# Expert weights in runs of 8 KB per partition, with strided transposes, in a hybrid encoder layer

**Profile.** How to read it: one execution, slowest core, us unless ns; L and a number is a source line. 1 busy time by engine, 2 the same in 40 slices (tenths; PEclk the granted TensorE clock), 3 DMA queues, 4 the chain that set the end, 5 groups by cost and what they waited for, 6 DMA issues and landing times. The chain is left out here.

```text
span 1871.2 us, 32601 instructions
## 1 busy us (share of the span) xinstructions
PE 1719.6 (92%) x10647; PEld 1531.3 (82%) x10648; DVE 1124.0 (60%) x1816; ACT 1089.9 (58%) x1720; POOL 361.3 (19%) x446
## 2 busy tenths in 40 slices
PE   6999995799999969999809999999999999999997
PEld 5999995698888868888608888888888888888886
DVE  4565653677777763233436776888748656554561
ACT  3577764777767751111125676888758666664561
POOL 1000001122222221000352222212122212222221
PEclk9999998899999969999859999999999999999999
DMA  8444344434444347555268987999969878776651
GB/s 283 170 164 191 154 160 144 147 138 149 146 145 146 127 149 225 185 191 202 102 164 276 340 288 251 365 370 364 361 202 315 274 257 291 226 249 215 197 172 28
DMA packets 174776, 398.69 MB, mean 213 GB/s; under 512 B 18104, under 2 KB 44176, under 8 KB 174704
## 3 DMA queue, kind: packets, MB, share of 16 engines
q1 hardware_dynamic: 157640, 355.00, 53.3%
q0 software_dynamic: 16960, 42.92, 9.4%
q10 hardware_dynamic: 120, 0.03, 0.0%
HBM read 311.59 MB, written 95.99 MB: 218 GB/s over the span
## 5 line engine op out<-in xcount | busy, mean ns | idle before, releaser
L2296 DVE TENSOR_TENSOR ring_w_lo<-ring_raw,ring_w_hi 128x1024 fp32r<-128x1024 f32 x380 | 444.9, 1220 | 120.7 <-ACT ring_w_hi L2246 120.7
L2246 ACT CAST ring_w_hi<-ring_raw 128x1024 fp32r<-128x1024 f32 x372 | 370.8, 1048 | 0.0
L2364 PE MATMUL moe_U_ps<-ring_w_hi,moe_x_hi 128*128 128x256 f32 x752 | 214.9, 286 | 0.0
L2368 PE MATMUL moe_U_ps<-ring_w_hi,moe_x_lo 128*128 128x256 f32 x752 | 211.6, 281 | 0.0
L2367 PE MATMUL moe_U_ps<-ring_w_lo,moe_x_hi 128*128 128x256 f32 x752 | 211.1, 281 | 0.0
L1340 PE MATMUL J_ps<-h_area,w_hi 128*128 128x256 f32 x512 | 153.2, 299 | 4.7 <-DVE h_area L906 3.4
L2364 PE MATMUL moe_G_ps<-ring_w_hi,moe_x_hi 128*128 128x512 f32 x376 | 149.6, 398 | 2.5 <-DVE moe_x_lo L2301 2.5
L2364 PE MATMUL moe_Y_ps<-ring_w_hi,moe_h_hi 128*128 128x512 f32 x376 | 151.7, 403 | 0.0
L2368 PE MATMUL moe_Y_ps<-ring_w_hi,moe_h_lo 128*128 128x512 f32 x376 | 149.6, 398 | 0.0
L2367 PE MATMUL moe_G_ps<-ring_w_lo,moe_x_hi 128*128 128x512 f32 x376 | 149.5, 397 | 0.0
L2368 PE MATMUL moe_G_ps<-ring_w_hi,moe_x_lo 128*128 128x512 f32 x376 | 149.4, 397 | 0.0
(11 more groups left out here) (313 smaller groups left out, 4186.7 us busy)
## 6 DMA issues: line engine op xcount, KB each, us to landing
ring_raw<-in_w_gate SPq DMA_DIRECT2D x64, 1024.0 KB, 7.4
ring_raw<-in_w_up SPq DMA_DIRECT2D x64, 1024.0 KB, 6.9
ring_raw<-in_w_down SPq DMA_DIRECT2D x64, 1024.0 KB, 8.6
x_in<-in_x SPq DMA_DIRECT2D x16, 512.0 KB, 3.9
s_h_hi<-h_area SPq DMA_DIRECT2D x16, 512.0 KB, 2.7
s_h_lo<-h_area SPq DMA_DIRECT2D x16, 512.0 KB, 3.6
h_area<-s_h_hi SPq DMA_DIRECT2D x16, 512.0 KB, 5.4
h_area<-s_h_lo SPq DMA_DIRECT2D x16, 512.0 KB, 6.2
```

The source lines that it names most:

```text
L2246: nc.scalar.copy(w_hi[:, n, :], raw[:, n, :]).then_inc(w_hi_ready, 1)
L2296: nc.vector.tensor_tensor(w_lo[:, n, :], raw[:, n, :], w_hi[:, n, :], ALU.subtract).then_inc(w_ready, 1)
L2364: leading = nc.tensor.matmul(out, hi, w_hi[:, slot, cols], start=first, stop=False)
L2368: return nc.tensor.matmul(out, lo, w_hi[:, slot, cols], start=False, stop=last)
```

**Timings so far.**

- median of 3 runs: 1870.98 us (1870.14 to 1871.87)
- profiled execution, own time: 1872.82 us
- profiled execution, span: 1871.2 us
- mean granted clock of TensorE: 0.961
- TensorE matmuls busy: 1719.6 us, 92%
- VectorE busy: 1124.0 us, 60%
- ScalarE busy: 1089.9 us, 58%
- hardware DMA queue q1: 157640 packets, 355.00 MB, 53.3% of the 16 engines

**Reference program.**

```python
def hierarchical_moe(xf, w_group, b_group, w_er, b_er, w_gate, w_up, w_down):
    ...   # top-1 group, top-2 experts in it, tokens sorted by expert into blocks
    def expert_block(args):
        xblk, e = args
        h = jax.nn.silu(xblk @ w_gate[e]) * (xblk @ w_up[e])
        return h @ w_down[e]
    yb = lax.map(expert_block, (xb, block_expert)).reshape(cap, D)
    y = jnp.zeros((T, D), jnp.float32).at[buf_tok].add(yb.astype(jnp.float32) * buf_w[:, None])
```

**Change tried.** A transfer of `w_gate` or `w_up` brings the same 512 rows as before into the same two slots, but partition p now gets rows 4p to 4p+3 of them, one run of 8 KB, where it got rows p, 128+p, 256+p and 384+p, in runs of 2 KB. A transfer of `w_down` gives partition p rows 2p and 2p+1 of its 256, one run of 8 KB in place of two of 4 KB. So that the contraction still pairs equal rows, the transpose of tokens for chunk c takes every fourth column of its block of 512, and that of the products every second column of its half of 256.

```diff
@@ load_pair @@
     if n < 2 * GP:
         rows = bass.ds(e * D + (n % GP) * 2 * P, 4 * P)
-        sp.dma_start(slots.rearrange("p k (a f) -> p (k a) f", a=2), io["w_gate" if n < GP else "w_up"][rows, :]
-                     .rearrange("(a p) f -> p a f", p=P)).then_inc(done, 16)
+        sp.dma_start(slots.rearrange("p k d -> p (k d)"), io["w_gate" if n < GP else "w_up"][rows, :]
+                     .rearrange("(p a) f -> p (a f)", p=P)).then_inc(done, 16)
     else:
         rows = bass.ds(e * FF + (n - 2 * GP) * P, 2 * P)
-        sp.dma_start(slots, io["w_down"][rows, :].rearrange("(k p) d -> p k d", p=P)).then_inc(done, 16)
+        sp.dma_start(slots.rearrange("p k d -> p (k d)"), io["w_down"][rows, :]
+                     .rearrange("(p k) d -> p (k d)", p=P)).then_inc(done, 16)
@@ transpose_x @@
                 for c in range(DC):
-                    last = nc.tensor.transpose(X_ps[:, c, :], x_rows[:, c * P:(c + 1) * P], ident[:, :])
+                    block, first = c // 4 * 4 * P, c % 4
+                    last = nc.tensor.transpose(X_ps[:, c, :], x_rows[:, block + first:block + 4 * P:4], ident[:, :])
@@ transpose_h @@
                         for f in range(2):
-                            f0 = half * HALF + f * P
-                            last = nc.tensor.transpose(H_ps[half][:, f, :], h_row[:, f0:f0 + P], ident[:, :])
+                            turned = h_row[:, half * HALF + f:(half + 1) * HALF:2]
+                            last = nc.tensor.transpose(H_ps[half][:, f, :], turned, ident[:, :])
```

**Forecast.** The prediction took TensorE to set the pace in the expert stage. Transfers off the path at 0 us and transpose steps at 0 us summed to 0, giving 1872 us, between 1867 and 1896.

**Outcome.** About level: a run takes 0.38% more time than it did.

The changed kernel takes 1876.89 us (median of 13 runs, 1874.13 to 1879.78) where the kernel before takes 1870.14 us in the same comparison (13 runs, 1867.87 to 1872.76): ratio 1.0038, 95% interval 1.0030 to 1.0045. It is 6.8 us slower. The time lies in the forecast range of 1867 to 1896, but not in the band within 0.2% that was called likeliest, and not at the forecast 1872.

The account below looks back on a forecast made before the run.

Parts of the forecast that it names:

- the band within 0.2%: Whole kernel: time stays within 0.2% of the kernel before, chance 0.58; faster had 0.08, slower 0.34.
- The transfers lie off the path: Weight transfers in the expert stage: fewer, longer packets, but no engine's wait names a weight transfer, so 0 us.
- Landings get a microsecond or two shorter: Weight transfers in the expert stage: each lands perhaps a microsecond or two sooner, none of it on the path.
- Longer packets may hold up gathers and accumulating stores, within the slack: Gathers and accumulating stores: longer packets may delay them, but their queue's owner has 4.5 us a tile to spare.
- The steps cost nothing, as the likelier case: TensorE's transpose weight loads, 376 at steps of 16 bytes and 188 of 8: no added time, 0 us.
- If a load reads at half rate, each transpose takes 0.11 us longer, 41 us in all: 376 token transposes: half-rate loads at 16-byte steps would give 1912 us; no chance of its own, slower overall 0.34.
- milder loss of 20 to 50 ns on each: Token transposes on TensorE: a smaller cost of the steps, 8 to 19 us in all; no chance of its own.

**Why the prediction was right on the transfers and missed on the transposes.**

**The main cause.** The kernel became 6.8 us slower because the transposes of tokens and products now load their stationary operand (the one that the weight load brings) from SBUF at steps of 16 and 8 bytes. Such a load takes 209 ns in place of 141, in a stage where TensorE sets the pace (busy 296.63 of 300 us between 1400 and 1700), and a tile takes 18.37 us in place of 18.20. The steps put alone into the kernel before, with its short transfers, gave the whole slowdown (1878.82 us, ratio 1.0045, interval 1.0030 to 1.0060); the long transfers alone gave none (1871.08 us, ratio 1.0004, interval 0.9994 to 1.0014). Over 46 tiles of the stage in the traces the steps alone added 8.01 us, the long transfers alone 0.07, and both together 8.05. Both transfers and transposes are needed for a correct kernel, so the change bought a thing worth nothing here with a thing that has a price.

**"The transfers lie off the path": right.** The forecast gave 0 us for them, since no wait of ScalarE, VectorE or TensorE named a weight transfer even where the DMA share was 1.02, between 1200 and 1300 us. A transfer of weights had about 19 us until its slots were needed and took 7.9 to 9.9 us. The only waits of these engines for expert weights in the whole trace are ScalarE's for the first expert's, ahead of the stage, 17.7 us before and 18.7 after. After the change a third of the packets moved the same bytes for 82.8% of the engines' time in place of 86.6% in that stretch, and nobody had waited for those 3.8 points: with the long transfers alone the time was that of before.

**"Landings get a microsecond or two shorter": not borne out, without effect.** Between 1200 and 1300 us `w_up` landed in 7.6 us for 7.9, `w_gate` in 10.1 for 9.2, and `w_down` in 10.8 for 9.9.

**"Longer packets may hold up gathers and accumulating stores, within the slack": right.** The stores landed in 11.8 us in place of 9.3 in the stretch from 1200 to 1300 us. The gathers landed in 9.8 us; the trace of before has no median for them, but in a kernel with its transfers they took 7.1. GpSimd had waited 4.5 us a tile for ScalarE's result; with the long transfers alone 1.0 us of that was left, and the time stood.

**"The steps cost nothing, as the likelier case": the step that failed.** The term of the sum was set to 0 without a reason given, and measured 7.8 us over the stage in the two traces, 6.8 us in the medians. It was wrong for the tokens: with the long transfers of `w_gate` and `w_up` and a step, of 16 bytes, in the token transposes alone the kernel took 1874.71 us and the stage 5.1 us more. By difference the other 2.7 us are those of the products at their step of 8 bytes, which the forecast priced nowhere. That the time still fell into the range of 1867 to 1896 is owed to the room that the range left for a cost of the steps, and not to the sum.

**"If a load reads at half rate, each transpose takes 0.11 us longer, 41 us in all": wrong in how a load's time reaches the path.** A load did become 68 ns longer, 48%. The path felt 0.10 us for eight transposes, 12 ns each. Loads overlap the matmuls and each other: eight loads that last 209 ns lie within 1.04 us, so one starts every 120 ns or so. Duration and spacing are two numbers, and only the spacing of a stream is on the path: 0.87 us over 8 was 109 ns, 0.97 over 8 is 121 ns. Why 68 ns come down to 12 is not shown; the record of the matmul behind each load also grew, from 272 to 283 ns. The "milder loss of 20 to 50 ns on each" was also above the measured 12.

The Trainium skill, "SBUF — State Buffer", in its note on cachelines, says that SBUF has 16-byte lines, that at least two hits per line are needed for full bandwidth, and that fp32 may be strided by 4 for free. This case does not bear that out for TensorE's weight loads: at a step of 2 (8 bytes, two elements in a line) a load took the same 209 ns as at a step of 4, neither was free, and a step of 8 (32 bytes), with one element in every second line, took 193 ns.

The Trainium skill, "TensorE: Matmul & The Clock Gate", section "Back-to-back issue gap", says that in a stream of loads and matmuls the spacing is set by both together, pipelined. The traces agree: loads 68 ns longer moved the spacing by 12 ns.

**What to carry to other kernels.**

Before making transfers finer or longer, look whether anyone waits for them: busy DMA engines with no wait on them are worth nothing, and what pays for their layout must then be free too. A layout moved from the DMA to an engine's access pattern is paid on that engine; on TensorE price it by the spacing of the instructions in the chain, not by the duration of a load. Compare the length of the stage that changed from its first to its last instruction: here it showed 7.8 us where the spans of the two profiled executions differed by 2.9.

**What was unexpected of the hardware.**

- A weight load of 128 float32 columns took 141 ns at unit step, 209 ns at 8 and at 16 bytes, and 193 ns at 32 bytes. Eight transposes took 0.87 us at unit step, 0.97 us at 16 bytes and 0.91 us at 32 bytes. So a load 52 ns longer added 5 ns to the spacing, and the next 16 ns added another 7. That the longest step is nearly free (1.4 us over 46 tiles, where 16 bytes cost 4.9) is measured; its reason stays open.
- Packets of 8 KB in the hardware queue made accumulating stores of the software queue land later between 1200 and 1300 us: 11.8 us with the whole change and 11.9 with the long transfers alone, where three kernels with the short transfers all have 9.3. The bandwidth was 365 GB/s before and after. Most of the delay comes only with `w_down`: with long transfers for `w_gate` and `w_up` alone the stores landed in 9.7 us.
